# Block 2's attention and routing placed ahead of three LayerNorm slices and of the output blocks

### What is the reference?

```python
c = depthwise_conv(c, conv31_w, conv31_b, (CONV_WIDTH // 2, CONV_WIDTH // 2))
c = jax.nn.silu(layernorm(c, conv_ln_g, conv_ln_b))
o = jnp.concatenate([rmsnorm(y_rnn, g_out_rnn), rmsnorm(c, g_out_conv)], axis=-1)
x = x + o @ w_out                        # the mixer's output
x = x + mem_cross_attn(x, mem, ...)      # 4 heads, 256 memory tokens
h = rmsnorm(x, g_peer)
q = (h @ w_pq).reshape(T, 8, 2, 128)
s = jnp.einsum('thpk,hpnk->thpn', q, sub_keys)
sv, si = lax.top_k(s, 16)                # per head and side, then the best 16 of 16x16 sums
ub = jnp.take(u_tab, idx, axis=0)        # 128 rows of u and of v for each token
vb = jnp.take(v_tab, idx, axis=0)
act = gelu(einsum('td,tkd->tk', xb, ub)) * g
x = x + einsum('tk,tkd->td', act, vb)
y = rmsnorm(x, g_final)
```

### What does the change do?

On DVE, `add_attention(2)`, `norm2(2)` and `h2(2)` go ahead of slice 3, and the four parts of `choose(2, q)` are put between the steps of slices 3 and 4. `gate_in` and `keep_index` go ahead of slice 5. All four parts now come before output block 1. Three dot products of block 2 are put before `roots(5)` and three after each output block, where before six stood after each of the blocks 3 to 6. On PE, `attended(2)`, `turn_x2(2)` and the whole score product go ahead of slice 3's later sums; V sums 6 to 11 come later among the slices, and V sums 12 to 15 stand before output block 1 instead of behind it. On ACT, `norm2(2)` and `keep_h(2)` go ahead of slice 3. SP's and POOL's lists are the same.

```diff
@@ scalar
             keep_probs(2)
-            slice_norm(3)
-            spread_to(TT + 9)
             norm2(2)
             keep_h(2)
+            spread_to(TT + 9)
+            slice_norm(3)
+            spread_to(TT + 12)
             slice_norm(4)
-            spread_to(TT + 12)
             slice_norm(5)
@@ vector
             probs(2)
+            add_attention(2)
+            norm2(2)
+            h2(2)
             center(3)
+            choose(2, 0)
             scale(3)
             glue(3)
-            add_attention(2)
-            norm2(2)
             roots(3)
-            h2(2)
+            choose(2, 1)
             center(4)
             scale(4)
+            choose(2, 2)
             glue(4)
             roots(4)
-            choose(2, 0)
+            choose(2, 3)
+            gate_in(2)
+            keep_index(2)
             center(5)
             scale(5)
             glue(5)
-            choose(2, 1)
+            dots_to(2 * PICKS + 3)
             roots(5)
             mix_out(m1, 1)
-            choose(2, 2)
+            dots_to(2 * PICKS + 6)
             mix_out(m1, 2)
-            choose(2, 3)
-            gate_in(2)
-            keep_index(2)
+            dots_to(2 * PICKS + 9)
             mix_out(m1, 3)
             for i in range(4, m1.nb):
-                dots_to(2 * PICKS + 6 * (i - 3))
+                dots_to(2 * PICKS + 9 + 3 * (i - 3))
                 mix_out(m1, i)
@@ tensor
             turn_probs(2)
+            attended(2, 0)
+            attended(2, 1)
+            turn_x2(2)
             means(3)
-            attended(2, 0)
+            score_streamed(2, 0, KD)
+            acc_to(TT + 9)
             variances(3)
-            attended(2, 1)
             conv_sums(3)
-            acc_to(TT + 9)
-            turn_x2(2)
+            acc_to(TT + 12)
             means(4)
-            score_streamed(2, 0, 4)
             variances(4)
-            score_streamed(2, 4, KD)
             conv_sums(4)
-            acc_to(TT + 12)
             means(5)
+            turn_index(2)
             variances(5)
             conv_sums(5)
+            acc_to(TT + EARLY)
             mix_out(m1, 1)
-            acc_to(TT + EARLY)
             for i in range(2, m1.nb):
                 mix_out(m1, i)
-                if i == 2:
-                    turn_index(2)
```

### What does the profiler show before the change?

One profiled execution on the slowest core, in us unless ns is written; L12 is line 12 of the kernel. 1 busy time (PEld: TensorE's weight loads), 2 busy tenths in 40 slices (PEclk: granted clock), 3 DMA queues, 4 the chain that ended last, 5 costly groups with the idle time before them and its releaser, 6 DMA issues.

```text
span 4564.1 us, 30641 instructions
## 1 busy us (share of the span) xinstructions
PE 2475.7 (54%) x9540; PEld 994.7 (22%) x9540; DVE 2641.9 (58%) x5769; ACT 578.8 (13%) x1186; POOL 2767.8 (61%) x2585
## 2 busy tenths in 40 slices
PE   8997768776566453354454355355355346333334
PEld 6653322342232121111111011011011012000000
DVE  4517887888235358558558557557647646744400
ACT  5322314301230000000000000000000000000000
POOL 0002567666222465777777777777777777777754
PEclk9998888888788776676576577677577568556566
DMA  5334888899554887999999999999999999999987
GB/s 198 118 121 161 278 272 323 326 417 417 229 189 145 309 312 270 384 408 349 388 410 352 380 412 360 383 405 367 369 401 373 365 379 380 356 401 420 409 305 276
DMA packets 406466, 1496.99 MB, mean 328 GB/s; under 512 B 44576, under 2 KB 49056, under 8 KB 397856
## 3 DMA queue, kind: packets, MB, share of 16 engines
q0 software_dynamic: 368640, 1342.34, 77.5%
q1 hardware_dynamic: 31008, 144.30, 8.3%
q10 hardware_dynamic: 6656, 8.39, 0.5%
HBM read 1463.40 MB, written 31.46 MB: 328 GB/s over the span
## 4 chain that ended last, share of the span: by engine, by line
POOL 38%; DVE 16%; DMA 15%; issue 14%; PE 14%; ACT 2%; DVEq 1%; POOLq 0%; ACTq 0%; SPq 0%
POOL arena L605 20%; POOL arena L589 17%; DMA arena<-in_u,IDX 11%; DVE arena L1239 6%; DMA arena<-in_v,IDXT 3%; PE ps L1767 3%; PE ps L1781 2%; PE ps L1818 2%; PE ps L1637 2%; DVE arena L1158 2%; PE ps L1659 1%; DVE CI L1285 1%; DVE CI L1294 1%; DVE arena L1288 1%; PE ps L1672 1%
## 5 line engine op out<-in xcount | busy, mean ns | idle before, releaser
L1239 DVE SCALAR_TENSOR_TENSOR arena<-arena 128x1024 f32<-128x1024 f32 x1280 | 1546.7, 1224 | 1018.8 <-DMA arena<-in_u,IDX 1007.6
L589 POOL DMA_INDIRECT arena<-in_u,IDX x1280 | 1426.1, 1114 | 1105.4 <-DVE arena L1239 409.6
L1781 PE MATMUL ps<-arena,ZB 128*32 128x512 f32 x5120 | 1012.5, 933 | 1784.8 <-DMA arena<-in_v,IDXT 1782.0
L605 POOL DMA_INDIRECT arena<-in_v,IDXT x1280 | 1339.3, 1046 | 674.5 <-issue 383.0
L1781 PEld LDWEIGHTS ps<-arena,ZB 128*32 128x32 f32 x5120 | 202.1, 146 | 2499.5 <-issue 2490.7
L1818 PE MATMUL ps<-arena 128*128 128x512 f32 x1216 | 555.8, 612 | 4.7 <-ACT arena L865 3.3
L1818 PEld LDWEIGHTS ps<-arena 128*128 128x128 f32 x1216 | 234.6, 198 | 342.2 <-issue 336.0
L1637 PE MATMUL ps<-arena 128*128 128x512 f32 (+1 forms) x768 | 289.2, 537 | 7.0 <-ACT arena L706 4.8
L917 ACT ACTIVATE ZB<-ACTT 128x4 f32<-128x4 f32 x320 | 57.7, 205 | 1746.9 <-PE ps L1781 1741.2
L1158 DVE SCALAR_TENSOR_TENSOR arena<-arena,cols 128x256 f32<-128x256 f32 (+1 forms) x232 | 205.2, 884 | 5.8
L1637 PEld LDWEIGHTS ps<-arena 128*128 128x128 f32 x768 | 149.5, 197 | 147.7 <-issue 138.0
(11 more groups left out here) (182 smaller groups left out, 1878.9 us busy)
## 6 DMA issues: line engine op xcount, KB each, us to landing
arena<-in_items SPq DMA_DIRECT2D x56, 1024.0 KB, 6.2
arena<-in_u,IDX POOLq DMA_INDIRECT x1280, 6.3
arena<-in_v,IDXT POOLq DMA_INDIRECT x1280, 6.2
arena<-x_scratch SPq DMA_DIRECT2D x18, 512.0 KB, 6.7
arena<-in_w_out SPq DMA_DIRECT2D x16, 512.0 KB, 9.7
wp_scratch<-arena SPq DMA_DIRECT2D x2, 4096.0 KB, 17.8
arena<-wp_scratch SPq DMA_DIRECT2D x8, 1024.0 KB, 4.8
arena<-wp_scratch SPq DMA_DIRECT2D x2, 4096.0 KB, 31.9
```

The costliest lines, as they stand in the source:

```text
L589: g.indirect_dma_start(out=u_slot[n % RU], out_offset=None, in_=a["u"], in_offset=bass.IndirectOffsetOnAxis(ap=IDX[b % 2][:, k:k + 1], axi ...
L605: g.indirect_dma_start(out=v_slot[group % VG * GROUP + quad], out_offset=None, in_=a["v"], in_offset=bass.IndirectOffsetOnAxis(ap=IDXT[b % ...
L1239: v.scalar_tensor_tensor(out=u_slot[n % RU], in0=u_slot[n % RU], scalar=1.0, in1=H[b % 2], op0=ALU.mult, op1=ALU.mult, accum_out=DOT[b % 2 ...
L1781: ins = t.matmul(ACC[b % 2][32 * quad:32 * quad + 32, half * BANK:(half + 1) * BANK], ZB[:, z + quad * ZW:z + quad * ZW + 32], v_slot[n % ...
```

### How long did it take before?

| what | us |
|---|---|
| median of 3 runs | 4563.93 (4558.6 to 4573.29) |
| profiled execution, its own time | 4565.87 |
| its span | 4564.1 |
| POOL busy | 2767.8 (61%) |
| DVE busy | 2641.9 (58%) |
| PE busy | 2475.7 (54%) |
| ACT busy | 578.8 (13%) |
| HBM traffic | 328 GB/s over the span |

### Did it help?

The edit hardly moved the run time (+0.48%).

| | us |
|---|---|
| median before, 9 runs | 4565.31 (4556.02 to 4573.57) |
| median after, 9 runs | 4584.60 (4575.79 to 4601.01) |
| ratio | 1.0048, 95% interval 1.0031 to 1.0064 |
| profiled execution before, after | 4565.87, 4577.18 |

The changed kernel is slower by 0.48%, between 14 and 29 us. The lower end lies just beyond the 0.3% that the prediction took as what a measurement can tell.

What follows compares the result with a forecast made beforehand. Predicted bound: the gather stream, held by the last output block's end. That end moves from 1532.0 to 1548.9 (21.6 gained at the scores, then serial routing, V sums, 95.9 + 0.5 of blocks): +17 us, 4581, range 4562 to 4600.

Steps and rivals of the forecast that it cites:

- end of the score product: Block 2's scores on PE: end at 1314.0 instead of 1335.6, with 0.5 for slice 3's first sum.
- V sums 6 to 8: On PE beside choose(2, 0): 16.2 us, because the third sum waits for its gather.
- V sums 9 to 11: On PE beside choose(2, 1): 19.1 us, taken from the slower of two rows, over 16.2 from the other.
- V sums 12 to 15: On PE ahead of output block 1: 21.3 us plus 2.9 for a slow start, ending at 1452.5.
- The new cost: All chooses, slices and V sums are over before the first output block starts, at 1452.5.
- 21.6 of gain at the scores: Block 2's score product ends 21.6 us earlier, as attention and scores no longer stand behind slice work.
- Output blocks without waits: Seven blocks at 13.7 us of PE each, 95.9 plus 0.5 for a cool start, with three dots fitting beside them.
- The rule that I weighed: Matmuls back to back in batches: one batch of output blocks worth 3.5 us, already in the sum.
- Faster: Rival: batch of output blocks starts before 1421.9, beginning at 1416 after the last choose; 20 us faster, 4544; chance 0.09.
- No change: Rival: PE's pauses are shorter than thought and V sums run at the quick rows; +11 us, 4575; chance 0.31.
- Much slower: Rival: tile store and reload, not the six dots, sets an output block's 18.7 us; +52 us, 4616; chance 0.07.
- The link from the stretch to the end: Kernel time changes by as much as the last output block's end, since V sum 16 and later gathers wait behind it.

Runs made afterwards that it cites:

- kernel 2: The changed kernel with V sums 12 to 15 behind output block 1 as before, and the dots one block later; 4584.01 us, ratio 1.0041.
- kernel 4: The changed kernel with slices 3 and 4 moved inside the score product and the chooses behind them; 4566.25 us, ratio 1.0003.
- kernel 1: The kernel before with only V sums 12 to 15 moved ahead of output block 1; 4570.66 us, ratio 1.0012.
- kernel 3: The kernel before with one dot behind each take of output blocks 2 to 7 instead of six behind each of blocks 3 to 6; 4555.15 us, ratio 0.9970.
- kernel 6: The changed kernel with slices, parts of chooses, V sums, dots and output blocks interleaved on PE and DVE; 4530.07 us, ratio 0.9922.
- kernel 8: kernel 7 with V sums 16 and 17 behind output blocks 5 and 6, and 29 dots instead of 24; 4516.06 us, ratio 0.9888.
- kernel 10: kernel 8 with kernel 7's 24 dots instead of 29, V sums 16 and 17 still inside the output blocks; 4508.02 us, ratio 0.9879.
- 11: kernel 10 with block 3's tokens also loaded by SP ahead of the 8 MB routing weight reload; 4512.91 us, ratio 0.9889.
- kernel 5: kernel 3 with a second tile for the output blocks' tokens, so SP loads two blocks ahead; 4552.95 us, ratio 0.9975.
- kernel 7: kernel 6 with a second tile for the output blocks' tokens; 4504.40 us, ratio 0.9859.
- kernel 12: The kernel before with only SP's load of block 3's tokens moved ahead of the 8 MB routing weight reload; 4568.69 us, ratio 1.0005.

### Why was the prediction right, point by point?

The forecast was +17 us in the stretch, 4581, slower with a chance of 0.60; measured were +16.6, a median of 4584.60, and slower. (The profiled execution, forecast at 4582.9, took 4577.18, as its stretch began 4.1 earlier.) Its steps, with measured times in before's count:

| step | predicted | measured |
|---|---|---|
| both halves of `attended` | 14.06 | 14.00 |
| end of `keep_h` | 1280.9 | 1282.0 |
| end of the score product | 1314.0 | 1317.1 |
| V sums 6 to 8 | 16.2 | 15.8 |
| choose(2, 1) begins | 1346.3 | 1349.0 |
| V sums 9 to 11 | 19.1 | 18.0 |
| choose(2, 2), choose(2, 3) begin | 1375.1, 1398.3 | 1376.8, 1400.1 |
| DVE's wait for slice 4's root | some 6 | 5.05 |
| V sum 12 begins | 1428.3 | 1430.9 |
| V sums 12 to 15 | 24.2 | 21.1 |
| first u gather of block 2 | 1443 | 1444.8 |
| output blocks begin | 1452.5 | 1451.9 |
| seven output blocks | 96.4 | 96.8 |
| end of the last one | 1548.9 | 1548.7 |

**Two terms were mis-sized and cancel.** The way to the end of the score product was 3.1 too short. I had priced slice 3's first sum at 0.5 and the turns at their quick rows, but PE came out of pauses of 5.51 and 1.32. The turns took 1.97 each and the sum 3.62, so 1.06 and 1.65 of the miss are there, and the rest in the pairs and waits. V sums 12 to 15 were 3.1 too long: I had added 2.9 to the four's 21.3 for a slow start. The slow start came, and it cost 1.7. Group 14 can be gathered only when V sum 12 is done, so a slow first sum delays the gather and with it the third sum: POOL got going 3.95 after the pair's start in place of 2.22 (1430.74 - 1426.79 against 1391.48 - 1389.26), and the third sum began 14.2 after it in place of 12.5. What the forecast did not have is the fourth sum, at 1.93 in place of 3.64. The windows view over it, before and after, shows why, in the last column but two, the granted clock:

```profile
1406.94:1410.51 3.57, 3.57 (x16) 0.66 (x16) 0.08 (x1) 0.00 (x0) 0.80 (x1) 0.50 1.03 422
```

```profile
1445.97:1447.90 1.93, 1.93 (x17) 0.55 (x17) 0.71 (x1) 0.00 (x0) 0.61 (x1) 1.00 1.03 418
```

The clock gave back what the slow start had cost. V sums 9 to 11 have no fourth, and their slow pair made them 18.0 where the quick V sums 6 to 8 took 15.8; the choice of 19.1 was 1.1 too high. That the end came within 0.2 of the forecast is thus luck: the mechanism stood, and single terms were off by up to 3.1 either way.

**The new cost stands as forecast.** All chooses, slices and V sums over before the first output block: shown by kernel 2, which leaves the V sums behind block 1 and is as slow, and by kernel 4, which fills DVE's idle time under the scores and gets 17.6 back. The prediction took 21.6 of gain at the scores as spent by the serial order behind them, and did not name the 29 us of idle DVE as what an order could win. The V sums' own place, which the forecast had down as the new cost together with the serial order, is the small part: kernel 1 puts it at +7.1 in the old order (+4.5 in the median, not clear of zero), and kernel 2 against the changed kernel at -4.0 in the new, no more than the scatter of a stretch.

**Output blocks without waits: right.** 13.8 each at a granted clock of 1.00. The rule that I weighed, the Trainium skill's Perfetto Trace Analysis, Matmul Optimizations, that matmuls should go back to back in batches, agrees: 96.75 for seven in one batch, and 16.10 for a block alone behind a pause in kernel 2. It is a second-order term here, as the change lost elsewhere.

**The rivals.** *Faster* would have needed the batch to start before 1421.9; it started at 1451.9, as each list runs in order. *No change* needed the quick rows for the V sums. They came close (18.0 and 21.1, against 16.2 and 21.3), and the slower way to the scores took 3.1 back. *Much slower* supposed that the tile's store and reload sets a block's pace. It did not in the changed kernel (4.2 in all), but kernel 3 shows that my argument against it was too weak. "DVE's wait is for PE there" was true only as long as the dots behind a block hid the reload. With dots spread one by one it cost DVE 23.5, and PE some 6 over five blocks.

**The link from the stretch to the end: right in size, unsupported in its reason.** That the time changes by as much as the end of the last block moves holds over all thirteen kernels to within 9 us. Inside the profiled executions, what follows the last block lasted 3032.1 before and 3030.8 after, and 3019.7 (kernel 6) to 3042.4 (kernel 8) in all of them. The reason given, V sum 16 and the gathers behind it, is not what holds it: kernels 10 and 11 take V sum 16 out of the way and gain nothing. The load on the DMA engines is a candidate, and stays unproven; what holds the link is open. Open too is why kernel 5's stretch of -19.7 gave -12.9 in the median while kernel 7's -54.7 gave -61.5. Each stretch is read from one execution, and these were not typical ones: kernel 5's was its fastest (4534.47 against a median of 4552.95), kernel 7's its slowest (4512.64 against 4504.40). Scatter may be all of it; that wasn't tested.

### What carries over to other kernels?

When a chain over two in-order engines is moved forward as a block, follow both lists: an engine that is idle for 29 us under another's product is the place for the small steps, and putting them behind the product gives back what moving it earlier had won. Before pricing the removal of a wait, ask which wait stands right behind it (the dots hid the tile's reload, worth 6 us of PE's time in five blocks between kernels 3 and 5), and fix both together. And find the event that the end follows before tuning what stands behind it: here every order that moved the last output block moved the end, and the four tried behind it did not, though why is only guessed at.

### What did the runs show of the hardware?

- After a pause PE's short work is slower: a pair of V sums 5.06 to 6.42 in place of 3.64, eight small turns 1.97 in place of 1.10. A granted clock of 0.50 stood in the windows view over slice 3's first sum (3.62 in place of 1.89), and 0.62 over the first pair of V sums 9 to 11. These are the 1.2 GHz level, and a mix of it and 2.4 GHz. Such a slow start costs time ahead of a wait for a gather too, where the slow sum is what frees the gather: the third V sum began 14.2 after a slow pair's start, 12.5 after a quick one's.
- A reload of 256 KB by SP landed in 3.8 us as a median in the kernel before and in 4.6 (2.6 to 7.9) in kernel 3, gathers running beside it in both. DVE's wait of up to 7.14 in kernel 3 holds more than that: SP first waited up to 5.5 for the store of the tile. The Trainium skill, DMA: Bandwidth & Descriptors, Issuing engines are not separate DMA queues, says that transfers of all issuing engines share the same 16 DMA engines. The trace agrees: SP's 8 MB and POOL's 28 gathers fill one share of 0.94 to 0.96 behind the output blocks.
- 8 MB of routing weights and 28 gathers move in 62 to 63 us at 366 to 370 GB/s, and the stretch in kernel 10 ran at 408; the two 4 MB loads took 32.8 us from issue to landing, as a median, in kernel 7. The two 512 KB loads that SP moves beside them, block 3's tokens and rows for block 1's last addition, took 34.9 us when issued behind them (before) and 6.1 ahead of them (kernel 12), as medians.
